# Eleven pieces of the first token tile's expert search move from behind the attention's score groups into the expert stage

## The edit

`FirstTile.dve` no longer takes eleven search pieces at the pair numbers 22 to 32 of the attention. In the expert stage VectorE takes eight pieces instead of three ahead of the first dots, and more between the six leading groups; the tail of three pieces a step behind them stays. The pieces themselves and their order are the same.

```diff
@@ FirstTile.dve
         nc.vector.reciprocal(ss[:, 2:3], ss[:, 2:3]).then_inc(self.h_inverse.sem, 1)
-        for i in range(22, 33):
-            yield i
-            next(K.first)
@@ peer_stage, VectorE
-                choose_on(3)
+                choose_on(8)
                 dve.wait_ge(first_rows.sem, first_rows.at(1))
                 dot_group(0)
                 join(1, 0)
                 join(1, 1)
                 invert_h(1)
                 dot_group(1)
-                choose_on(1)
+                choose_on(2)
                 join(2, 0)
                 join(2, 1)
                 invert_h(2)
                 dot_group(2)
                 join(3, 0)
-                choose_on(1)
+                choose_on(2)
                 dot_group(3)
                 join(3, 1)
                 invert_h(3)
-                choose_on(1)
+                choose_on(2)
                 dot_group(4)
-                choose_on(3)
+                choose_on(5)
                 dot_group(5)
```

## What the kernel has to compute

```python
def peer_ffn(h, w_q, keys1, keys2, u, v):          # h in chunks of 128 tokens
    q = (hc @ w_q).reshape(-1, PEER_HEADS, PEER_KEY_DIM)
    s1 = jnp.einsum('chd,nd->chn', q[..., :half], k1)
    s2 = jnp.einsum('chd,nd->chn', q[..., half:], k2)
    v1, i1 = lax.top_k(s1, PEER_TOPK)
    v2, i2 = lax.top_k(s2, PEER_TOPK)
    cand_s = v1[..., :, None] + v2[..., None, :]   # 16 x 16 candidates
    best_s, best_pos = lax.top_k(cand_s, PEER_TOPK)
    expert = jnp.take_along_axis(cand_i, best_pos, axis=-1)
    g = jax.nn.softmax(best_s, axis=-1)
    act = jax.nn.gelu(jnp.einsum('cd,chkd->chk', hc, u[expert]), approximate=False)
    return jnp.einsum('chk,chkd->cd', g * act, v[expert])
```

## Baseline

| what | before |
| --- | --- |
| median of 3 runs | 4380.31 us (4379.37 to 4383.92) |
| the profiled execution: its time, its span | 4380.82 us, 4379.1 us |
| VectorE busy over the span | 1706.5 us (39%) |
| GpSimd busy over the span | 1098.5 us (25%) |
| u gathers (line 3134) | 512, 945 ns each on GpSimd |
| v gathers (line 3134) | 512, 960 ns each on GpSimd |
| dots (line 3413) | 512, 1217 ns each on VectorE |

### Profiler output for the unedited kernel

One profiled execution on the slowest core, in us unless ns is written; L12 is line 12 of the kernel. 1 busy time (PEld: TensorE's weight loads), 2 busy tenths in 40 slices (PEclk: granted clock), 3 DMA queues, 4 the chain that ended last, 5 costly groups with the idle time before them and its releaser, 6 DMA issues. The chain is left out here.

```text
span 4379.1 us, 45506 instructions
## 1 busy us (share of the span) xinstructions
PE 3774.8 (86%) x17106; PEld 2506.8 (57%) x17106; DVE 1706.5 (39%) x3677; ACT 618.1 (14%) x1557; POOL 1098.5 (25%) x1162
## 2 busy tenths in 40 slices
PE   7989999998989999999999988997766767666665
PEld 3455777744747888888999984474322222222222
DVE  2051231013730000000000015648878776877655
ACT  1121000013420000000000003143201111001011
POOL 0010000001400000000000000004667777777775
PEclk9989999999989999999999998988888888888888
DMA  3143675230029888898777754126989999999998
GB/s 116 44 160 124 228 260 188 91 131 0 20 84 275 306 303 297 306 312 297 251 257 254 247 207 123 38 71 244 365 327 382 419 414 418 416 417 416 418 419 330
DMA packets 546951, 1092.05 MB, mean 249 GB/s; under 512 B 37449, under 2 KB 334806, under 8 KB 546694
## 3 DMA queue, kind: packets, MB, share of 16 engines
q1 hardware_dynamic: 394778, 539.66, 36.3%
q0 software_dynamic: 150768, 546.25, 31.1%
q10 hardware_dynamic: 1276, 4.51, 0.3%
HBM read 1069.02 MB, written 21.30 MB: 249 GB/s over the span
## 5 line engine op out<-in xcount | busy, mean ns | idle before, releaser
L3230 PE MATMUL banks<-peer_ring,consts 128*128 128x512 f32 x1512 | 838.7, 715 | 384.5 <-DMA peer_ring<-in_peer_v_dram,peer_expert 364.3
L3230 PEld LDWEIGHTS banks<-peer_ring,consts 128*128 128x128 f32 x1512 | 336.8, 230 | 881.1 <-DMA peer_ring<-in_peer_v_dram,peer_expert 454.3
L3413 DVE SCALAR_TENSOR_TENSOR peer_ring<-peer_ring,banks 128x1024 f32<-128x1024 f32 x512 | 594.1, 1217 | 261.7 <-DMA peer_ring<-in_peer_u_dram,peer_expert 260.5
L3134 POOL DMA_INDIRECT peer_ring<-in_peer_u_dram,peer_expert x512 | 483.7, 945 | 557.8 <-POOLq L2777 355.6
L3134 POOL DMA_INDIRECT peer_ring<-in_peer_v_dram,peer_expert x512 | 491.6, 960 | 185.6 <-issue 140.2
L2013 DVE TENSOR_TENSOR experts_hid<-experts_gs,banks 128x128 f32<-128x128 f32 (+1 forms) x224 | 66.6, 297 | 1175.3 <-ACT experts_gs L1983 1175.3
L1890 PEld LDWEIGHTS banks<-rows_xt,experts_wg 128*128 128x128 f32 x3584 | 446.8, 192 | 44.4 <-issue 44.2
L1890 PE MATMUL banks<-rows_xt,experts_wg 128*128 128x128 f32 (+1 forms) x3584 | 462.4, 282 | 10.5 <-DMA experts_wu<-in_moe_w_up_dram 8.5
L1890 PE MATMUL banks<-rows_xt,experts_wu 128*128 128x128 f32 (+1 forms) x3584 | 461.5, 282 | 0.0
L1890 PEld LDWEIGHTS banks<-rows_xt,experts_wu 128*128 128x128 f32 x3584 | 441.4, 192 | 0.0
L405 PE MATMUL banks<-xT,proj_w 128*128 128x512 f32 (+1 forms) x720 | 319.9, 602 | 8.1 <-PEq L3554 4.7
(11 more groups left out here) (503 smaller groups left out, 3615.6 us busy)
## 6 DMA issues: line engine op xcount, KB each, us to landing
experts_wg<-in_moe_w_gate_dram SPq DMA_DIRECT2D x112, 1024.0 KB, 5.1
experts_wu<-in_moe_w_up_dram SPq DMA_DIRECT2D x112, 1024.0 KB, 7.6
experts_wd<-in_moe_w_down_dram SPq DMA_DIRECT2D x112, 1024.0 KB, 8.0
ada_w<-in_w_ada_dram SPq DMA_DIRECT2D x12, 2048.0 KB, 8.0
ffn_wg<-in_ffn_w_gate_dram SPq DMA_DIRECT2D x22, 1024.0 KB, 7.9
ffn_wu<-in_ffn_w_up_dram SPq DMA_DIRECT2D x22, 1024.0 KB, 10.4
ffn_wd<-in_ffn_w_down_dram SPq DMA_DIRECT2D x22, 1024.0 KB, 11.8
y_rows<-blank SPq DMA_DIRECT2D x1, 12288.0 KB, 42.2
```

The costliest lines, as they stand in the source:

```text
L3134: pool.indirect_dma_start(out=ring[:, slot_of(kind, n, b), :], out_offset=None, in_=tables[kind == "value"], in_offset=bass.IndirectOffset ...
L3230: last = nc.tensor.matmul(ps[bank + hf][:, :], diag[:, n % 2 * B + b, :], ring[:, slot_of("value", n, b), hf * 512:(hf + 1) * 512], start= ...
L3413: nc.vector.scalar_tensor_tensor(row, row, 1.0, rows_at, ALU.mult, ALU.mult, accum_out=acts[:, t % 2, at:at + 1]).then_inc(dotted[q].sem, 1)
```

## Forecast, written ahead of the run

TensorE was taken to bound the late attention; behind it expert numbers, GpSimd's gathers and VectorE's dots follow in order. 24 + 12 - 5 - 2 = 29 us on 4380.3 gave 4409 us, range 4398 to 4418.

## Measured

Run time went up by 0.90%.

| what | before | changed |
| --- | --- | --- |
| median of 4 runs each | 4379.84 us (4376.08 to 4383.92) | 4420.61 us (4417.49 to 4422.20) |
| ratio, 95% interval | | 1.0090 (1.0075 to 1.0105) |
| the profiled execution: its time, its span | 4380.82 us, 4379.1 us | 4417.49 us, 4415.7 us |
| VectorE, GpSimd busy over the span | 1706.5, 1098.5 us | 1708.2, 1092.4 us |

The change makes the kernel slower by 40.8 us, 0.9%. VectorE and GpSimd are busy as long as before; what grew is waiting. The profiled execution of the changed kernel is the fastest of its four, so its span shows 36.6 of the 40.8 us.

What follows compares the result with a forecast made beforehand.

Steps and rivals of the forecast that it cites:

- TensorE bounds the late attention: Late attention: TensorE is full, 20.00 of 20.00 us, so only VectorE's last two search pieces there hold anything up.
- The 2 us themselves: Attention: what it gives back once the eleven search pieces are taken out, about 2 us.
- 24 us of VectorE come onto the path ahead of the sixth group: Leading groups: of 26 us taken out of the attention, one 2.2 us piece leaves for later steps; 24 us remain.
- The 4.79 us wait for TensorE is filled: Leading groups: the added waits are set against VectorE's old 4.79 us wait for TensorE, now filled; 5 us in the sum.
- Waits are added: Leading groups: first dots wait some 5 us for rows, the fifth group's late gathers cost about 7; 12 us together.
- What the leading groups lose is lost for good: Behind the first six groups: gathers run one after the other until nearly the end, carrying the 29 us to the end.
- Landing was put at 2 us after four issues: First dots: four gathers at 1.24 us and an estimated 2 us of landing leave them waiting some 5 us.

## Review

### Why the prediction was right on the direction and too small

Slower was forecast, at 4409 us with a range to 4418; it came to 4420.6. The forecast added up VectorE's leading stretch, from the end of the attention to the end of the sixth group: 24 us of search, 12 us of new waits, less 5 us of a wait filled and 2 us given back by the attention. The terms, in turn:

- TensorE bounds the late attention, so taking search pieces out of it gives back little: right in kind. TensorE is busy 20.00 of 20.00 us with and without them. The 2 us themselves are not shown: the attention took 153.7 and 150.1 us in the two profiles with the eleven pieces in it, 151.9 to 152.1 in the three without, and 155.0 in the one with seven.
- 24 us of VectorE come onto the path ahead of the sixth group: right. The search ahead of it grew from 20.7 to 44.9 us, 24.2.
- The 4.79 us wait for TensorE is filled: right; it is 0 after.
- "Waits are added", some 5 us for the first rows and about 7 for the fifth group's, 12 in all: this is the step that failed. They are 23.4 us: 8.40 and a further 0.24 for the first group, 9.68 and 5.13 ahead of the two halves of the fifth. The sum with 23.4 in place of 12 is 24.2 + 23.4 - 4.8 = 42.8 us, and the leading stretch grew by 43.1 (101.9 to 145.0).
- What the leading groups lose is lost for good: nearly. The stretch behind them was 1290.4 us against 1293.9, and the median moved by 40.8 us. In the kernel before, the DMA engines move 414 GB/s on average from 3300 to 4300 us, as full as in the busiest stretches of the leading groups, which leaves little room to catch up.

The wait was mis-sized for two reasons. Landing was put at 2 us after four issues, an estimate with no row of the trace behind it; in the changed kernel the fourth gather's record ended at 3007.85 us (3006.91 + 0.94) and the first dot started at 3013.28, 5.4 us later. The first half of the fifth group shows the same: its first gather was issued at 3079.05 us and its first dot started 9.4 us later, where about 7 was forecast. The landing time was to be had beforehand: the DMA view of the kernel before gives 5.9 us from issue to landing for a u gather in its leading groups, of which the record on GpSimd is some 0.94 us. And the second half of the fifth group was put at nothing, without a reason. Its gathers now run while the 2 MB of the later tiles' query weights load (issued at 3084.80 us). With that load held back until the group's dots were done, the second half waited 0.45 us instead of 5.13. Of the 11.4 us that were missing, about 3.6 and 2.7 are landing, at the two places, and 5.1 are the second half.

The main cause of the slowdown is therefore twofold: 24.2 us of search that the full attention hid now stand on VectorE's path, and expert numbers that come late expose the gathers' whole way from issue to landing, twice, for 23.4 us of waits; 4.8 us of an old wait are filled. Both kinds are shown by runs. With the search left in the attention and only the new counts in the expert stage, so eight more pieces ahead of the sixth group and no numbers late, the kernel took 4389.1 us, +9.9. With the second part of the search finished behind the second group, at the same VectorE work, the time fell by 13.1 us to 4407.5 and the fifth group's 14.8 us of waits were gone. With the first part back in the attention it fell by 16.2 to 4404.4, but there search and wait go together: the first group's 8.6 us are read from the trace, and no run takes them away alone.

The Trainium skill has a price for such a transfer: the page DMA: Bandwidth & Descriptors, in Anatomy of one DMA — SWDGE (gpsimd) path, fits about 2.0 us plus the bytes over 436 GB/s for a DMA that GpSimd issues. For the 512 KB of one gather (128 rows of 4 KB) that makes an estimate of 3.2 us. The DMA view here shows a median of 6.3 us in the changed kernel's leading stretch, where several gathers are in flight at a time; the measurement decides, and no run here shows one gather alone.

### What to carry to other kernels

Work that hides behind a full engine costs next to nothing there, and its whole length, less the waits that it fills, where its own engine sets the pace; an idle engine in the later stage is not the same as room on its path. Where a result feeds an address, the time that counts is when it is written plus issue plus landing, so ask for each consumer what stands between the last write and its first use: here the fifth group's numbers came right before its dots, and moving the last four pieces of their search forward by one and two groups was worth 13 us at no change of work. When transfers shift, look at what else will be in the DMA queues at the new time, and price landing by the DMA view of the kernel at hand.

### What the runs showed of the hardware

A gather of 128 rows of 4 KB is on GpSimd's record for some 0.94 us and lands some 6 us after its issue. The DMA view of the changed kernel between 3000 and 3130 us, and of the kernel before between 2980 and 3100 us (output and input, queue, operation, count, KB where it is one size, median us to landing):

```profile
mix<-in_w_peer_q_dram SPq DMA_DIRECT2D x1, 2048.0 KB, 19.2
peer_ring<-in_peer_u_dram,peer_expert POOLq DMA_INDIRECT x56, 6.3
peer_ring<-in_peer_v_dram,peer_expert POOLq DMA_INDIRECT x8, 9.1
```

```profile
mix<-in_w_peer_q_dram SPq DMA_DIRECT2D x1, 2048.0 KB, 12.7
peer_ring<-in_peer_u_dram,peer_expert POOLq DMA_INDIRECT x60, 5.9
```

The 2 MB load took 19.2 us to land beside the gathers, and 12.7 us in the kernel before, where fewer ran beside it; an estimate for it alone, at 416 GB/s, is 5.0 us. The gathers suffer too: the last one of the fifth group's second half took 10.5 us from issue to use beside the load and 6.2 us with the load moved behind it. So neither queue goes first. The Trainium skill, in DMA: Bandwidth & Descriptors under Queues, rings and completion order, says that each DMA engine takes turns between the queues that have work for it, packet by packet; the landing times of both sides agree with that, though no run here shows the turns themselves.
